# Splitting the weights of a hybrid encoder layer in the place they are loaded to

**Trace summary.** One profiled execution on the slowest core, in us unless ns is written; L12 is line 12 of the kernel. 1 busy time (PEld: TensorE's weight loads), 2 busy tenths in 40 slices (PEclk: granted clock), 3 DMA queues, 4 the chain that ended last, 5 costly groups with the idle time before them and its releaser, 6 DMA issues.

```text
span 233.2 us, 3164 instructions; the slowest of 8 cores (226.1 to 233.2 us)
## 1 busy us (share of the span) xinstructions
PE 198.3 (85%) x1069; PEld 165.1 (71%) x1069; DVE 165.2 (71%) x224; ACT 142.8 (61%) x265; POOL 137.5 (59%) x121
## 2 busy tenths in 40 slices
PE   6299996289449999999999649999998899989784
PEld 3277775168238988888868438888997899867583
DVE  4458443289975477887788982869888696499982
ACT  2486362476213687664999024848988698596830
POOL 0079949199920579985077944215586441489970
PEclk9679999859967999999999959999999999999999
DMA  3975678885530326666023461003999893019002
GB/s 53 288 254 180 180 206 217 248 241 156 169 93 1 77 72 196 182 184 160 24 80 101 122 188 50 3 0 51 276 266 182 158 317 121 0 27 302 33 5 85
DMA packets 24783, 32.35 MB, mean 139 GB/s; under 512 B 5744, under 2 KB 12528, under 8 KB 24768
## 3 DMA queue, kind: packets, MB, share of 16 engines
q1 hardware_dynamic: 20784, 31.31, 47.2%
q10 hardware_dynamic: 3984, 0.85, 2.1%
HBM read 31.58 MB, written 0.57 MB: 138 GB/s over the span
## 4 chain that ended last, share of the span: by engine, by line
PE 38%; POOL 18%; DMA 14%; DVE 12%; ACT 8%; issue 7%; SPq 1%; POOLq 1%; ACTq 0%; DVEq 0%
POOL w_ring L557 10%; PE ps L1104 9%; PE ps L1105 8%; PE ps L1106 8%; DMA x_stage<-xT_d 8%; DMA w_stage<-w_in_d 7%; PE ps L1281 3%; PE ps L1266 2%; DVE tab_k L867 2%; ACT w_ring L633 2%; PE ps L1208 2%; DVE tab_q L866 2%; POOL w_ring L565 1%; POOL ring_ht L557 1%; POOL OT L572 1%
## 5 line engine op out<-in xcount | busy, mean ns | idle before, releaser
L557 POOL TENSOR_TENSOR w_ring<-w_stage,w_ring 128x512 fp32r<-128x512 f32 (+1 forms) x63 | 94.1, 1523 | 54.7 <-ACT w_ring L633 54.6
L1104 PE MATMUL ps<-w_ring,hT 128*128 128x512 f32 (+1 forms) x171 | 64.7, 378 | 14.4 <-POOL w_ring L557 7.7
L1105 PE MATMUL ps<-w_ring,hT 128*128 128x512 f32 (+1 forms) x171 | 62.4, 365 | 0.0
L1106 PE MATMUL ps<-w_ring,hT 128*128 128x512 f32 (+1 forms) x171 | 62.3, 364 | 0.0
L1104 PEld LDWEIGHTS ps<-w_ring,hT 128*128 128x128 f32 x171 | 33.8, 198 | 22.0 <-issue 10.1
L633 ACT ACTIVATE w_ring<-w_stage 128x512 fp32r<-128x512 f32 (+1 forms) x65 | 35.9, 596 | 9.2 <-DMA w_stage<-w_in_d 8.9
L1106 PEld LDWEIGHTS ps<-w_ring,hT 128*128 128x128 f32 x171 | 33.5, 196 | 5.4
L1105 PEld LDWEIGHTS ps<-w_ring,hT 128*128 128x128 f32 x171 | 33.7, 197 | 4.5
L843 DVE SCALAR_TENSOR_TENSOR hT<-x_stage,small,hT 128x64 fp32r<-128x64 f32 (+2 forms) x17 | 15.9, 975 | 16.4 <-ACT hT L658 11.2
L1021 DVE TENSOR_TENSOR PT<-ps,PT 128x512 fp32r<-128x512 f32 (+1 forms) x32 | 18.4, 618 | 5.1 <-ACT PT L765 5.1
L765 ACT ACTIVATE PT<-ps 128x512 fp32r<-128x512 f32 (+1 forms) x32 | 15.8, 544 | 6.9 <-PE ps L1266 6.2
(11 more groups left out here) (182 smaller groups left out, 422.7 us busy)
## 6 DMA issues: line engine op xcount, KB each, us to landing
w_stage<-w_in_d SPq DMA_DIRECT2D x48, 256.0 KB, 4.5
x_stage<-xT_d SPq DMA_DIRECT2D x7, 512.0 KB, 9.1
w_stage<-w_out_d SPq DMA_DIRECT2D x12, 256.0 KB, 3.2
U<-strip_scratch SPq DMA_DIRECT2D x8, 216.0 KB, 5.7
w_stage<-w_pgate_d SPq DMA_DIRECT2D x6, 256.0 KB, 6.7
w_stage<-w_in_d SPq DMA_DIRECT2D x8, 128.0 KB, 2.3
U<-strip_scratch SPq DMA_DIRECT2D x8, 128.0 KB, 5.7
raw_vb<-w_pgate_d SPq DMA_DIRECT2D x4, 256.0 KB, 8.4
```

The source lines that it names most:

```text
L557: gp.tensor_tensor(slot[:, 1, 0:w], staged(s), slot[:, 0, 0:w].bitcast(F32), ALU.subtract).then_inc(w_lo_pool, 1)
L1104: pe.matmul(dst, lhs[0], rhs[0], start=first, stop=False, skip_group_check=skip)
L1105: pe.matmul(dst, lhs[1], rhs[0], start=False, stop=False, skip_group_check=skip)
L1106: return pe.matmul(dst, lhs[0], rhs[1], start=False, stop=last, skip_group_check=skip)
```

**Timings so far.**

| | before |
|---|---|
| time, median of 3 runs | 235.55 us (234.27 to 236.41) |
| the profiled execution's own time | 235.0 us |
| its span on the slowest core | 233.2 us (cores from 226.1 to 233.2) |
| TensorE matmul busy | 198.3 us, 85% |
| VectorE busy | 165.2 us, 71% |
| ScalarE busy | 142.8 us, 61% |
| GpSimd busy | 137.5 us, 59% |
| moved by DMA | 32.35 MB, mean 139 GB/s |

**Task.**

```python
h = rms_norm(x, ln_g[i])
qa, ka, va, ga, qb, kb, vb, gb = jnp.split(h @ w_in[i], list(SPLITS), axis=-1)
qa = rms_norm(qa, qn_a[i]) * scale;  ka = rms_norm(ka, kn_a[i])      # 8 heads of 64
ya = mixture_of_dilations(qa, ka, va, rel_bias)                      # windows 128, 512, 2048, dilations 1, 4, 16
qb = apply_rope(rms_norm(qb, qn_b[i]), cos, sin) * scale             # 8 heads
kb = apply_rope(rms_norm(kb, kn_b[i]), cos, sin)                     # 2 key heads
yb = gqa_dense_blocks(qb, kb, vb)
y = jnp.concatenate([ya * jax.nn.silu(ga), yb * jax.nn.silu(gb)], axis=-1)
x = x + y @ w_out[i]
x = x + (p[i] @ w_ple[i]) * jax.nn.sigmoid(x @ w_pgate[i])
```

**Modification.** Weights and inputs are loaded into the place where their low part will stand, and the low part is written over them: the staging buffers are gone, and the rings become 9 high parts and 17 low parts. The low parts of the input projection are made by VectorE, except those of the dense keys and values, of which GpSimd makes both parts. Of the 32 slices behind the input projection GpSimd splits the first 21, ten of them once the dense keys are normalised and eleven in attention units 1 to 12; ScalarE and VectorE split the other 11. The mean squares come from token rows of x, loaded in addition (8 blocks of 128 tokens), by ScalarE's squaring with an accumulated sum, in place of squares of the transposed x, sums on VectorE and 8 transposes on TensorE. In the first sweep the KA slice of a block comes ahead of the query slices of the block before; the second sweep is put in a new order, too, and the items run in the order 0, 6, 7, 1 to 5, 8, 9. Small constants are packed into fewer transfers, which SyncE's queue issues instead of ScalarE's.

The diff, cut to its core (`raw_act`, item and copy code that only moved is left out):

```diff
-RING = 9
+HI_RING, LO_RING = 9, 17
 WARM_UP, WARM_COLS = 3, 416
-STAGES = 6
 BIASES = 5
 UNITS = NB + NA
 
-
-
 OUT_ORDER = [(c, k) for ks in ((4, 5, 6, 7), (0, 1), (2, 3)) for c in range(2) for k in ks]
+
+
 SLICES = []
-for k in range(KT):
-    e = k == KT - 1
-    SLICES += [("in", k, KA, 512, TILES_A * e), ("in", k, QA, 512, e), ("in", k, QB, 512, e)]
-for k in range(KT):
-    e = k == KT - 1
-    SLICES += [("in", k, KVB, 256, MT // 2 * e), ("in", k, GA, 512, e), ("in", k, GB, 512, e)]
-for k in range(KT):
-    SLICES += [("in", k, VA, 512, TILES_A * (k == KT - 1))]
+for k in range(KT + 1):
+    if k < KT:
+        SLICES += [("in", k, KA, 512, TILES_A * (k == KT - 1))]
+    if k:
+        SLICES += [("in", k - 1, c0, 512, int(k == KT)) for c0 in (QA, QB)]
+S_GATES = len(SLICES)
+
+
+def kvb(k):
+    return ("in", k, KVB, 256, MT // 2 * (k == KT - 1))
+
+
+def gate(k):
+    return [("in", k, c0, 512, int(k == KT - 1)) for c0 in (GA, GB)]
+
+
+STEPS = []
+for step in range(KT):
+    first = len(SLICES)
+    if step == 0:
+        SLICES += [kvb(0), kvb(1)]
+    elif step < KT - 1:
+        SLICES += [kvb(step + 1)] + gate(step - 1)
+    else:
+        SLICES += gate(KT - 2) + gate(KT - 1)
+    STEPS += [range(first, len(SLICES))]
+S_VA = len(SLICES)
+SLICES += [("in", k, VA, 512, TILES_A * (k == KT - 1)) for k in range(KT)]
+V_LAST = 3
+STEPS += [range(S_VA + k, S_VA + k + 1) for k in range(KT - V_LAST)]
...
+RING_PAIRS, HT_PAIRS, KB_PAIRS, VB_PAIRS = (HI_RING + LO_RING) // 2, 4, 2, 2
+LO_ONLY = (LO_RING - HI_RING) // 2
...
+def by_pool(s):
+    return S_OUT <= s < S_OUT + PAIRS or SLICES[s][0] == "in" and SLICES[s][2] == KVB
+
+
+
+EARLY = 10
+SPLIT_AT = {1: 10, 2: 11, 3: 12, 4: 13, 5: 14, 6: 15, 7: 16, 9: 17, 10: 18, 11: 19, 12: 20}
...
+SQUARES = {0: (0,), 1: (1, 2), 2: (3,), 3: (4,), 4: (5,), 5: (6, 7)}
+STATS = {1: (0, 1), 4: (1, 4), 5: (4, MT + 1)}
...
-        ring = alloc(ctx, "w_ring", [P, RING, 2, 512], F32R)
-        stage = alloc(ctx, "w_stage", [P, STAGES, 512])
+        hi_ring = alloc(ctx, "w_high", [P, HI_RING, 512], F32R)
+
+        with ExitStack() as st:
+            lo_ring_in = alloc(st, "w_loaded", [P, LO_RING, 512])
+        lo_ring = alloc(ctx, "w_low", [P, LO_RING, 512], F32R)
...
+            hT_in = alloc(st, "hT_loaded", [P, KT, 2 * SEQ + HD])
         with ExitStack() as st:
             hT = alloc(st, "hT", [P, KT, 2 * SEQ + HD], F32R)
...
+        def high_free(eng, s):
+
+            if HI_RING <= s < S_OUT:
+                wait_used(eng, s - HI_RING)
+
+        def low_free(eng, s):
 
             n = s - S_OUT
-            if s < RING:
-                return
-            if n < RING:
-                wait_used(eng, s - RING)
-            elif n < RING_OUT:
+            if n < 0:
+                if s >= LO_RING:
+                    wait_used(eng, s - LO_RING)
+            elif n < RING_PAIRS:
+                wait_used(eng, in_pair(n))
+            elif n < IN_KB:
                 eng.wait_ge(acc_ready, ACC_OUT)
-            else:
-                wait_used(eng, s - RING_OUT)
-
-        def stage_free(eng, s):
-
-            m = s - S_RAW
-            if m < 0:
-                if s >= STAGES:
-                    wait_split(eng, s - STAGES)
-            elif m < RAW_HT:
-                eng.wait_ge(acc_ready, ACC_OUT)
-            elif m < RAW_EARLY:
+            elif n < IN_VB:
                 eng.wait_ge(s_ready, NB)
-            elif m < RAW_EARLY + STAGES:
-                wait_split(eng, S_RAW + m - RAW_EARLY - STAGES)
-            elif m < RAW:
+            elif n < PAIRS:
                 eng.wait_ge(pv_done, NB)
             else:
-                wait_split(eng, s - RAW)
-
-        def stage_in(eng, s):
-            at, before = stage_slot(s)
-            eng.wait_ge(w_in_s[at], 16 * (before + 1))
+                wait_used(eng, s - PAIRS)
...
+            for s in range(S_GATES):
+                _, k, c0, _, _ = SLICES[s]
+                if s == 0:
                     for c in range(2):
-                        sp.dma_start(xst[:, 0, 512 * c:512 * c + 512], xT[0:P, 512 * c:512 * c + 512])\
+                        sp.dma_start(x_raw(0, 512 * c, 512 * c + 512), xT[0:P, 512 * c:512 * c + 512])\
                             .then_inc(x_first[c], 16)
                         if c == 0:
                             load_slice(0)
-                else:
-                    sp.dma_start(xst[:, k % 2, :], xT[k * P:(k + 1) * P, :]).then_inc(x_in[k % 2], 16)
-                for s in range(max(3 * k, 1), 3 * k + 3):
-                    load_slice(s)
-            for s in range(3 * KT, S_OUT + RING):
+                    continue
+                if c0 == KA:
+                    sp.dma_start(x_raw(k, 0, SEQ), xT[k * P:(k + 1) * P, :]).then_inc(x_in[k], 16)
                 load_slice(s)
-                if s == 5 * KT + 4:
-                    sp.wait_ge(strip_add, 3)
-                    sp.dma_start(strip_t.ap(), strip_s[:, :]).then_inc(strip_out, 16)
-            sp.wait_ge(item_norm, N_ITEMS)
-            sp.dma_start(xo[:, :], x_own).then_inc(own_in, 16)
+            for s in range(S_GATES, STEPS[1].stop):
+                load_slice(s)
...
-            def lo_slice(s):
-                if s in LO_DVE:
-                    return
-                w = SLICES[s][3]
-                gp.wait_ge(w_hi, hi_count(s))
-                slot = ring_slot(s)
-                gp.tensor_tensor(slot[:, 1, 0:w], staged(s), slot[:, 0, 0:w].bitcast(F32),
...
+                slice_in(gp, s)
+                high_free(gp, s)
+                link(gp.tensor_copy(high(s), loaded(s)))
+                gp.tensor_tensor(low(s), loaded(s), high(s).bitcast(F32), ALU.subtract).then_inc(w_lo_pool, 1)
...
+            for s in range(S_GATES, S_VA):
+                if s == STEPS[2].stop:
                     gp.wait_ge(bias_in, 48)
                     gp.tensor_copy(onehot[:, :], onehot_in[:, :]).then_inc(onehot_set, 1)
-                lo_slice(s)
+                if by_pool(s):
+                    split_slice(s)
+            gp.wait_ge(kb_norm, 1)
+            for s in range(S_OUT, S_OUT + EARLY):
+                split_slice(s)
...
-            for s in range(S_RAW, NS):
-                lo_slice(s)
...
+                slice_in(act, s)
+                high_free(act, s)
+                act.activation(high(s), loaded(s), ACT.Copy).then_inc(w_hi, 1)
+
+            def load_rows(m):
+                if m >= ROW_BUFFERS:
+                    act.wait_ge(xn_sq, m - ROW_BUFFERS + 1)
+                act.dma_start(xn[m % ROW_BUFFERS][:, :], x_rows[m * P:(m + 1) * P, :])\
+                    .then_inc(xn_in[m % ROW_BUFFERS], 16)
+
+            def square_rows(m):
+                act.wait_ge(xn_in[m % ROW_BUFFERS], 16 * (m // ROW_BUFFERS + 1))
+                rows = xn[m % ROW_BUFFERS][:, :]
+                act.activation(rows, rows, ACT.Square, accum_out=msx[:, m:m + 1]).then_inc(xn_sq, 1)
...
-                dv.wait_ge(w_hi, hi_count(s))
-                slot = ring_slot(s)
-                dv.tensor_tensor(slot[:, 1, 0:w], staged(s), slot[:, 0, 0:w].bitcast(F32),
-                                 ALU.subtract).then_inc(w_lo_dve, 1)
...
+            def row_stats(c0, c1):
+
+                dv.wait_ge(xn_sq, min(c1, MT))
+                if c1 > MT:
+                    link(dv.tensor_copy(msx[0:HD, MT:], msx[P - HD:, MT - 1:MT]))
+                link(dv.tensor_scalar(msx[:, c0:c1], msx[:, c0:c1], 1.0 / D_MODEL, EPS, ALU.mult, ALU.add))
+                dv.tensor_scalar(eps64[:, c0:c1], msx[:, c0:c1], HD * EPS, None, ALU.mult).then_inc(stat_sum, 1)
...
-                    if step == 0:
-
-                        pe.wait_ge(x_add, KT)
-                        pe.wait_ge(raw_act, 4)
-                        pe.wait_ge(raw_dve, 4)
-                        for m in range(MT):
-                            ins = pe.transpose(STAT_BANKS[:, m, :], xacc[:, m * P:(m + 1) * P], ident[:, :])
-                        ins.then_inc(stat_ready, 1)
...
-            for q in range(RING_OUT, NS - S_OUT):
-                if q == RING_OUT + 7:
+            for q in range(PAIRS, NS - S_OUT):
+                if q == PAIRS + 3:
                     yt_low(2)
-                if q == 22:
+                if q == LATE - 2:
                     add_x(0)
-                if q == 24:
+                if q == LATE - 1:
                     add_x(1)
                 if q == LATE:
                     xn_low()
-                if S_OUT + q in LO_DVE:
-                    lo_slice(S_OUT + q)
+                lo_slice(S_OUT + q)
```

More of the change, by code:

```diff
@@ L94, with in_pair, lo_cell, split_count @@
 NS = len(SLICES)
[L95 to L99, removed]
+RING_PAIRS, HT_PAIRS, KB_PAIRS, VB_PAIRS = (HI_RING + LO_RING) // 2, 4, 2, 2
+LO_ONLY = (LO_RING - HI_RING) // 2
+PAIRS = RING_PAIRS + HT_PAIRS + KB_PAIRS + VB_PAIRS
+IN_HT, IN_KB, IN_VB = RING_PAIRS, RING_PAIRS + HT_PAIRS, RING_PAIRS + HT_PAIRS + KB_PAIRS
```

(147 more changed lines are left out.)

458 lines of the change are left out of this document (210 added, 248 removed).

**Predicted.** The prediction took the first sweep's feed of split weights, not TensorE, as the bound. Terms of -14, -2, +3, -4 and -3 summed to -20 us, 235.5 to 215.5; it predicted 215 us, likely 206 to 226.

**After the run.** Run time went down by 11.3%.

| | before | changed |
|---|---|---|
| time, median of 4 runs | 235.66 us (234.27 to 236.41) | 208.82 us (208.40 to 209.66) |
| ratio to before, 95% interval | | 0.887 (0.882 to 0.892) |
| profiled execution's own time | 235.0 us | 209.66 us |
| its span, slowest core | 233.2 us | 207.9 us (cores from 202.7) |
| VectorE busy | 165.2 us | 152.5 us |

The kernel is 26.8 us faster.

A forecast was written before the change was run, and what follows sets the result against it.

The forecast's parts named there:

- First sweep, -14 us: First sweep: subtract on VectorE, transfers up to 17 slices ahead and no sums of squares there remove most TensorE holes, -14 us.
- The subtract at 1.06 us on VectorE: First sweep: each inner slice's subtract costs VectorE 1.06 us, giving 5.2 us per input block, under TensorE's 5.8.
- Transposes of the sums, -2: Transposes of the sums of squares on TensorE: dropping them saves 2 us.
- second sweep, +3: Second sweep: TensorE is already dense, and two more subtracts per step make VectorE the tight engine, +3 us.
- Dense keys, -4: Dense keys' rotation: its operations, 1.6 to 1.8 us each beside GpSimd's splits, run without them, -4 us.
- The end, -3: End of the kernel: 21 of 32 slices are split beforehand and GpSimd leaves the path, -3 us.
- The other side: VectorE's subtracts at up to 1.6 us pace both sweeps, GpSimd's splits delay attention: about 238 us; slower had chance 0.07.

**Why the prediction was right, and where it was wrong.**

The forecast was faster, 215 us within 206 to 226; measured were 208.8 us. Direction and range held; the gain was 26.8 us where 20 were summed up. The account given for the largest term, 14 of the 20 us, does not hold as it stands, so that the sum came this near is in part luck.

**The main cause.** Some 20 of the 25 us between the two profiled executions lie in the first sweep (17.6 us on the median of the cores), and most of that comes from work that the sweep did not need and that made the low part of an input block late: the rotation tables, computed by VectorE between blocks 6 and 7 and stretched by GpSimd's subtracts beside them, and the mean squares, which VectorE summed between the blocks and for which the loading of the next input block waited. In the kernel before, TensorE waited 6.8 to 10.4 us per core for low parts of the input; on the slowest core all 6.8 us lie behind the tables, and it ran at half its clock for 5 us after that. With the tables moved behind the first sweep alone, the kernel before took 227.2 us, 8.3 less; with the mean squares left out as well, 222.5 us, 13.0 less, and the sweep ended 11.7 of the 17.6 us earlier. From the other side: the changed kernel with the tables back in the sweep and GpSimd's subtracts beside them took 215.2 us, 6.4 more.

**First sweep, -14 us, from three things: the subtract on VectorE, transfers that run ahead, no sums of squares on VectorE.** The size was low (-19.8) and the mechanism wrong in the main. With GpSimd's subtract put back alone the changed kernel took 209.2 us; with transfers held to 6 slices and 2 blocks ahead 208.6 us; with both, 209.9 us. The third thing is borne out: leaving the squares out of the kernel before took 4 to 9 us off, though the runs do not say how much of it is VectorE's sums and how much the input buffers that the squares held. The step that failed was the first sentence of the prediction, that the feed of split weights holds TensorE. It was read from GpSimd's 94.1 us of busy time, and the same row has 54.7 us in which GpSimd waited for ScalarE; at 3 x 1.5 us a block it stays under the 5.8 us a block that TensorE had in the prediction. The feed had a share, not the main one: with tables and squares out of the way TensorE still waited 3.7 to 6.0 us per core for low parts of weights. The chain of waits that ended last had the tables in plain sight, 11.7 us in a row, with a TensorE that meanwhile waited 6.8 us, and they got no term. The size was low for a smaller reason too: the sweep was taken to last about 62 us, and by the trace it lasts 65.4 us; the 46 us forecast for it came out at 45.6.

**The subtract at 1.06 us on VectorE.** It measured 0.703 us on average. The 1.06 us was the mean of two instructions of the kernel before: one took 0.69 us at 9.85 us, before GpSimd's first subtract at 11.2 us, and the other, at 208.5 us, took 1.43 us. By the Trainium skill ("VectorE: DVE Perf Modes", section "The TRN2 errata — SBUF-src ops pay a fixed extra latency per instruction", its formula for a float32 `tensor_tensor`) 512 columns take (512 + 151)/0.96, an estimate of 691 ns; the trace of the changed kernel, with a median of 685 ns, agrees.

**Transposes of the sums, -2, and second sweep, +3, VectorE the tight engine.** Together +1 was forecast and +2.1 measured. The sign of the net was right; the two parts were not measured apart. The eight transposes lasted about 1 us in the trace of the kernel before. In the second sweep of the changed kernel TensorE waited for VectorE once for long, 1.7 us, so that VectorE paced it is not shown.

**Dense keys, -4.** Measured are -2.6 us for the stretch from the second sweep's end through the third. The rotation's operations did fall from 1.6 to 1.8 us to 0.69 us, six of them about 6 us in all, so a part of it was not on the path. Why is not shown; VectorE also took the subtracts of the third sweep's slices.

**The end, -3.** Measured are -3.6 us: TensorE is busy 9.76 of 190 to 200 us, where GpSimd's subtracts had left it 8.0 in 210 to 220. That eleven splits inside attention delay it did not come about: 43.9 us against 44.4.

**The other side, VectorE pacing both sweeps and the time about 238 us.** It rested on subtracts of 1.6 us. One of the 57 took that long, and the median was 0.685 us; the change itself took GpSimd out of most of the first sweep.

**Open.** In the first sweep of the kernel before about 6 of the 17.6 us (median of the cores) are not accounted for by squares and tables; they go with TensorE's waits for low parts of weights, and which part of the change removed these is not shown. Short transfers added 1.2 us, inside the intervals, when VectorE was late. The new order of the slices (keys ahead), the longer ring and the packed constants were not tried alone. The squares' parts (sums, squaring, the wait of the input buffers) were not taken apart.

**What to carry to other kernels.**

Before an engine with much busy time is called the limit, look at what its own idle time waited for, and at what the engine that TensorE does wait for was doing just before; a block of work that nobody needs yet may stand in the middle of its queue. Work on VectorE that reads two SBUF operands is costed beside GpSimd and without it, from two rows, since small instructions can suffer most: 128x32 took 1.2 us in place of 0.19. A long hole on TensorE is paid twice here: behind the 6.78 us hole the matmuls ran at half the clock for 5 us. And two causes that feed the same wait do not add up: the first sweep ended 10 us earlier with the tables moved, 11 us earlier with the squares left out, and 11.7 us earlier with both.

**What the runs showed of the hardware.**

- Small VectorE instructions beside a GpSimd that subtracts without a pause can last nearly as long as GpSimd's instructions do: 128x32 took 1.24 us in the kernel before and 1.25 us on average with tables and GpSimd back, against 0.19 us with GpSimd idle; GpSimd's own subtract took 1.5 to 1.6 us on average. Not every one is held: of the 128x256 instructions between them, 0.42 us without GpSimd, two of four took 0.41 us in the kernel before and the others 1.56 and 2.25 us. A `tensor_scalar` with one SBUF input, 128x64, was stretched as well, 1.30 us against 0.18 us.
- That fits the Trainium skill, "SBUF — State Buffer", section "Who interferes with whom": the two engines share a pair of SBUF ports; an instruction of VectorE with two SBUF inputs contends with a GpSimd instruction that reads SBUF, and one in a two-port mode contends with GpSimd, where "the other **fully blocks**". The times of 128x32, 1.24 us against 0.19, and of the ten table instructions, 10.1 us against 2.2, agree with it.
- GpSimd's 128x512 subtract took 1.28 to 1.30 us, with one exception of 1.78 us, in attention of the changed kernel. Put back in the first sweep beside VectorE, its median was 1.30 us, its longest 2.29 us and its mean 1.58 us, so some of them are stretched too.
- Behind the 6.78 us hole of the kernel before, TensorE's matmuls of 512 columns stood 0.43 us apart for some 5 us, at a granted clock of 0.50 (1.2 GHz), before they came 0.23 us apart at 1.00 (2.4 GHz). Behind the 4.2 us hole of the changed kernel with tables and GpSimd's subtracts back it was the same: 0.50 from 51.0 to 56.3 us, then 1.00.
- The DMA engines moved 303 to 322 GB/s on this core over 10 to 40 us of the changed kernel, at a busy share of 1.0; before, no slice of the first sweep passed 288 GB/s.
